# Weight conversions in 144 paced pieces, and attention's exponentials and bias products taken two units at a time

## The chip, the cores and the metric

The kernel runs as one program on all 8 cores of one Trainium2 chip. The cores share no data while it runs: each takes 4,096 of the 32,768 token positions (4 sequences of 8,192, two cores for each sequence) and recomputes keys and values of the 2,048 positions ahead of its own. The metric is the device time in microseconds of the slowest core, as a median over runs.

## The reference

One decoder layer on x of shape (4, 8192, 1024), in float32:

```
a = RMSNorm(x)
[u_pool | q | k | v] = a @ w_in                  # 1024 -> 512 + 3 * 512
A = pooling mixer: trailing means over 2/4/8/16 positions minus the token, a 128x128 map per group, a scale
B = 8 heads of 64: q, k normed; for (window, dilation) in (128,1), (512,4), (2048,16):
      p = exp(q.k + bias(distance));  num += p @ v;  den += sum(p)      # 128 queries against 256 keys
    B = num / den
h = x + concat(A, B) @ w_out
y = h + relu(RMSNorm(h) @ w_up)^2 @ w_down       # 1024 -> 4096 -> 1024
```

The scores are masked outside the window. The kernel writes exp(score + bias) as exp(score) times a table of exp(bias), with zeros where the mask is.

## The kernel before

Matmuls are bf16 with float32 sums, 512 positions (a block) at a time. Everything is planned in Python: `make_plan` writes one list of steps, and each engine's function (`pe`, `act`, `dve`, `pool`, `sp`) goes through the same list and issues its own part of each step. So the list's order is the order on every engine and on both DMA queues that matter: SP's (plain loads and stores) and POOL's (loads of x and whatever has to change type, since those go through POOL). An engine that waits holds up all that stands behind it in its own queue.

Three stages follow each other, overlapping at the seams.

**Projection**, 12 blocks. Blocks 0 to 3 give keys and values only; blocks 4 to 11 (`OWN_ORDER`, 16 groups of 8 matmuls each) give u, q, k and v. q and k are normed by a chain over PE, ACT, DVE or POOL and stored to DRAM (`qsc`, `ksc`) through a ring of five buffers `zs`, v is stored to `vsc`, the pooled part to `mixs`.

**Attention**, 2 chunks x 8 heads x 24 units = 384 units. A unit is 512 columns of scores: step S is four 128x128 matmuls into a PSUM bank (L839), an exponential on ACT to `PTr` (L988), the product with the bias table on DVE to `PT` (L1171), and step PV, the matmuls with v (L868, L877, L880). Units are planned two at a time: S of pair k, then PV of pair k-2. Two heads make 48 units and share the loads of K, Q and V (`KL`, `QL`, `VL1`, `VL2`), one buffer for V and two for K; a V load waits until the last PV that reads its buffer. After units 15 and 23 of a head come Ln and copies of the sums (`ON`, L997 and L1182), and after an odd head the final product (`OY`, L1002, L1189) and its store to `mixs`.

**MLP**: out projection (L889), norm, up (L902) and down (L911), 8 blocks. While `attention` plans units below `alone` = 204, no MLP matmul is between them; from there on MLP steps are spread between the units. The first MLP block needs `mixs` loaded to `mixb` (step `LM`, planned at unit 197), and its weights as bf16.

The weights come as float32. `convert` copies one 128x4096 part of w_out, w_up or w_down from DRAM to DRAM as bf16, 18 parts in all, on POOL's queue. `CONV_AT` puts 12 of them into blocks 4 to 11, one or two for each, and `attention` the other six at units 24, 48, ... 144. On POOL such a step is a single DMA and waits for nothing (L1274, L1276, L1278).

## Time and profile before

| | us |
|---|---|
| median of 3 runs (1721.97 to 1959.81) | 1730.71 |
| the profiled execution | 1722.68 |
| its span on the slowest core, core 0 | 1721.1 |
| spans of the other seven cores | 1705.2 to 1718.3 |

Busy shares of core 0: PE 90%, PEld (weight loads of PE) 47%, DVE 47%, ACT 41%, POOL 9%. In time the span divides like this: projection to about 404 us, attention alone from there to 613 us, where the first MLP matmul starts, attention and MLP together to about 1134 us, MLP alone to the end. In the page's 40 slices of 43 us PE is near full everywhere but in slices 1, 4, 8 and 10 to 15 (counted from 1). Matmul time from 643 us on is 1061 of 1078 us, at the full granted clock. What the 90% hides is the first 643 us: 483 us of matmul records, at a clock that falls to half in places.

### The profile page before, as it was taken

What the parts mean: (1) busy time and instruction counts of PE and PEld (TensorE: products, weight loads), DVE (VectorE), ACT (ScalarE), POOL (GpSimd) and SP (SyncE); (2) the same over time, 40 slices, a digit from 0 to 9 for tenths busy, and PEclk for the clock granted to TensorE, in tenths of its full rate; (3) what the DMA queues carried; (4) which work ended last, traced back from release to release, by engine and by line L of the source; (5) the groups of instructions that cost most, each with busy time, mean ns of one, the idle gap of its engine ahead of it and who ended that gap; (6) DMA issues with size and microseconds to landing.
All of it is one profiled execution on the core that took longest, in us unless ns stands there. A gap on an engine that the chain in (4) does not pass through costs nothing.

```text
span 1721.1 us, 31685 instructions; the slowest of 8 cores (1705.2 to 1721.1 us)
## 1 busy us (share of the span) xinstructions
PE 1544.1 (90%) x10101; PEld 804.9 (47%) x10256; DVE 810.6 (47%) x1329; ACT 697.8 (41%) x1197; POOL 147.4 (9%) x146
## 2 busy tenths in 40 slices
PE   3996999597376759999999999999999999999999
PEld 1443444244376635455555555554444444444444
DVE  2466775476377744544544554452332332333330
ACT  3655875466378724423532442341131131221220
POOL 1323442243000000000000000000000000000000
PEclk8999999898689879999999999999999999999999
DMA  9799889957967735756675765556765765756553
GB/s 181 173 185 171 128 145 192 197 116 124 118 185 219 211 93 187 216 180 201 198 221 155 240 198 155 181 178 181 214 195 169 231 181 172 227 177 184 171 159 117
DMA packets 167838, 306.57 MB, mean 178 GB/s; under 512 B 36608, under 2 KB 74624, under 8 KB 164800
## 3 DMA queue, kind: packets, MB, share of 16 engines
q1 hardware_dynamic: 161104, 272.61, 53.3%
q0 software_dynamic: 5280, 31.61, 14.3%
q8 instruction: 91, 1.49, 0.4%
q14 instruction: 67, 0.55, 0.1%
q10 hardware_dynamic: 1296, 0.31, 0.1%
HBM read 290.93 MB, written 64.01 MB: 206 GB/s over the span
## 4 chain that ended last, share of the span: by engine, by line
PE 79%; DMA 10%; SPq 3%; issue 3%; DVE 3%; ACT 2%; POOL 0%; DVEq 0%; ACTq 0%; POOLq 0%
PE ps L911 25%; PE ps L902 24%; PE ps L801 12%; PE ps L889 7%; PE ps L839 4%; DMA ksc<-arena 4%; DMA qsc<-arena 2%; PE ps L868 1%; PE ps L877 1%; DMA arena<-xT 1%; DMA arena<-vsc 1%; PE ps L774 1%; PE ps L880 1%; DMA mixs<-arena 1%; SPq L1356 1%
## 5 line engine op out<-in xcount | busy, mean ns | idle before, releaser
L911 PE MATMUL ps<-arena 128*128 128x512 bf16 x1996 | 452.3, 379 | 2.7
L902 PE MATMUL ps<-arena 128*128 128x512 bf16 x1990 | 446.4, 380 | 3.2 <-issue 0.2
L911 PEld LDWEIGHTS ps<-arena 128*128 128x128 bf16 x2048 | 199.0, 98 | 233.2 <-issue 0.6
L902 PEld LDWEIGHTS ps<-arena 128*128 128x128 bf16 x2048 | 199.0, 98 | 232.3 <-issue 2.4
L1022 ACT ACTIVATE arena<-ps 128x512 f32<-128x512 f32 x256 | 153.0, 597 | 348.6 <-PE ps L902 329.1
L1211 DVE TENSOR_TENSOR arena<-arena 128x512 bf16<-128x512 f32 x256 | 177.0, 693 | 247.9 <-ACT arena L1022 247.9
L801 PE MATMUL ps<-arena 128*128 128x512 bf16 (+1 forms) x1254 | 289.6, 380 | 4.4 <-DVE arena L1058 3.1
L988 ACT ACTIVATE arena<-ps 128x512 bf16<-128x512 f32 x384 | 203.4, 605 | 131.9 <-PE ps L839 101.2
L1171 DVE TENSOR_TENSOR arena<-arena 128x512 bf16<-128x512 bf16 x384 | 160.4, 429 | 156.3 <-ACT arena L988 89.2
L801 PEld LDWEIGHTS ps<-arena 128*128 128x128 bf16 x1280 | 124.8, 99 | 154.2 <-issue 13.4
L839 PE MATMUL ps<-arena 128*128 128x128 bf16 x1536 | 133.7, 233 | 34.4 <-DMA arena<-qsc 22.2
L1010 ACT ACTIVATE arena<-arena 128x512 f32<-128x512 f32 x64 | 40.3, 630 | 245.4 <-DVE arena L1195 206.4
L889 PE MATMUL ps<-arena 128*128 128x512 bf16 x498 | 122.0, 387 | 17.3 <-DMA arena<-mixs 14.1
L839 PEld LDWEIGHTS ps<-arena 128*128 128x128 bf16 x1536 | 106.7, 124 | 37.5 <-issue 36.5
L1195 DVE TENSOR_TENSOR arena<-ps,arena 128x512 f32<-128x512 f32 x64 | 44.2, 691 | 159.8 <-PE ps L889 159.7
L1216 DVE TENSOR_TENSOR arena<-ps,arena 128x512 f32<-128x512 f32 x64 | 44.1, 690 | 140.2 <-PE ps L911 140.2
L889 PEld LDWEIGHTS ps<-arena 128*128 128x128 bf16 x512 | 50.0, 99 | 77.3 <-issue 23.1
L1110 DVE TENSOR_TENSOR arena<-ps,arena 128x512 f32<-128x512 f32 x80 | 66.8, 838 | 27.1 <-PE ps L801 26.0
L877 PE MATMUL ps<-arena 128*128 128x64 bf16 x1024 | 47.7, 201 | 33.1 <-DMA arena<-vsc 16.0
L1252 POOL TENSOR_TENSOR arena<-arena 128x512 bf16<-128x512 f32 x48 | 65.8, 1379 | 133.5 <-ACT arena L961 102.9
L959 ACT ACTIVATE arena<-ps,small 128x512 f32<-128x512 f32 x80 | 54.5, 682 | 48.2 <-PE ps L807 26.1
L953 ACT ACTIVATE arena<-arena 128x512 bf16<-128x512 f32 x80 | 49.7, 622 | 55.4 <-DVE arena L1110 55.3
(71 smaller groups left out, 966.0 us busy)
## 6 DMA issues: line engine op xcount, KB each, us to landing
arena<-wup_bf SPq DMA_DIRECT2D x256, 256.0 KB, 3.2
arena<-wdn_bf SPq DMA_DIRECT2D x256, 256.0 KB, 2.9
arena<-xT SPq DMA_DIRECT2D x8, 2048.0 KB, 8.9
arena<-wo_bf SPq DMA_DIRECT2D x64, 256.0 KB, 3.3
out<-arena SPq DMA_DIRECT2D x64, 256.0 KB, 2.2
arena<-vsc SPq DMA_DIRECT2D x72, 192.0 KB, 5.2
arena<-vsc SPq DMA_DIRECT2D x16, 768.0 KB, 6.7
arena<-xT POOLq DMA_DIRECT2D x22, 512.0 KB, 12.3
```

The costliest lines, as they stand in the source:

```text
L801: t = e.matmul(o, lhsT=lhsT, rhs=rhs, start=kt == 0, stop=kt == 7)
L839: t = e.matmul(o, lhsT=lhsT, rhs=rhs, start=True, stop=True)
L877: t = e.matmul(o, lhsT=lhsT, rhs=x[:, :, par, :], start=first, stop=False, skip_group_check=True)
L889: t = e.matmul(bank(k["bank"]), lhsT=wring[k["wt"] % NW][:, j, :], rhs=mixb[:, j, :], start=j == 0, stop=j == 7)
L902: t = e.matmul(bank(k["bank"]), lhsT=wring[k["wt"] % NW][:, j, :], rhs=cT[:, j, :], start=j == 0, stop=j == 7)
L911: t = e.matmul(bank(k["bank"]), lhsT=wring[k["wt"] % NW][:, j, :], rhs=ffT[:, 8 * q + j, :], start=q + j == 0, stop=q == 3 and j == 7)
L988: e.activation(out=PTr[i % 4], in_=bank(b), func=AF.Exp).then_inc(S["mb%d" % b], 1)
L1022: e.activation(out=rl[k["u"] % 2], in_=bank(k["bank"]), func=AF.Relu).then_inc(S["mb%d" % k["bank"]], 1)
L1110: e.tensor_tensor(out=o, in0=x, in1=y, op=ALU.mult).then_inc(S["mb%d" % bk], 1)
L1171: e.tensor_tensor(out=PT[i % 4].rearrange("p (a b) -> p a b", a=2), in0=PTr[i % 4].rearrange("p (a b) -> p a b", a=2), in1=bass.AP(tab.ten ...
L1211: e.tensor_tensor(out=ffT[:, k["f"], :], in0=r, in1=r, op=ALU.mult).then_inc(S["ff"], 1)
L1252: e.tensor_tensor(out=zs[z % 5].rearrange("p (a r) -> p r a", r=4), in0=r4(raw[z % 4]), in1=r4(rsqk[z % 2]), op=ALU.mult).then_inc(S["z_mu ...
```

## The change

Four things are done.

1. Each conversion is cut into 8 pieces of 16 rows, 144 DMAs in all. `CONV_AT` puts 12 pieces into each of blocks 4 to 11, and `attention` one at every fourth unit from 8 to 196. On POOL each piece first waits until PE has finished the projection groups (`mm`) and the S steps (`sc`) planned so far.
2. Below `alone`, one exponential of 128x1024 reads two PSUM banks and writes a double buffer `PTr2`, and one product of 128x1024 writes `PT2`. A semaphore `wx` counts these exponentials, and later users of the banks wait for it. PV of either unit waits for the pair's product.
3. The loads of the first attention pair (and K of the second) are issued one at a time, at every third group from block 8 on, where they were issued together. What loads must wait for (`stores`) is recorded when the data's last store is planned (`P.stored`), where it was whatever had been planned when the load came up.
4. `alone` is 212, where it was 204, and the MLP steps are spread from 212 on.

The same bytes are moved and the same values computed.

```diff
-CONV_AT = {b: (2, 10) if b % 2 else (6,) for b in range(4, NBLK)}
+CONV_AT = {b: (1, 2, 3, 5, 6, 7, 9, 10, 11, 13, 14, 15) for b in range(4, NBLK)}
...
 def convert(P):
-    i = P.count("conv")
+    n = P.count("conv")
+    i, part = n // 8, n % 8
     P.bump("conv_o" if i < 2 else "conv_u" if i < 10 else "conv_d%d" % (i - 10), 16)
-    P.add("CONV", i=i)
+    P.add("CONV", i=i, part=part, mm=P.total["mm"], sc=P.total.get("sc", 0))
...
-        k["stores"] = {n: P.total[n] for n in ("zst0", "zst1", "zst2", "zst3", "zst4")}
+        k["stores"] = {n: P.stored[k["c"]][n] for n in ("zst0", "zst1", "zst2", "zst3", "zst4")}
...
-            bank = (2 + i) % 4 if i < alone else 2 + i % 2
-            use = P.bump("mb%d" % bank)
+            two = i < alone
+            bank = (2 + i) % 4 if two else 2 + i % 2
+            use = P.total.get("mb%d" % bank, 0) if two else P.bump("mb%d" % bank)
             P.bump("sc")
...
+            if two and i % 2:
+                P.wide[bank - 1] = P.wide[bank] = P.bump("wx") + 1
...
+            if i == 30:
+                P.stored[2] = dict(P.total)
...
             if b == 8 and i == 5:
                 assert not tab
-                for ld in [x for x in loads if x[0] == 0]:
-                    loads.remove(ld)
-                    emit_load(P, ld[1], ld[2])
+                P.stored[1] = dict(P.total)
+            if P.stored and i % 3 == 2 and loads[0][0] == 0:
+                ld = loads.pop(0)
+                emit_load(P, ld[1], ld[2])
...
-    fill += spread(items[:cut], 204, 386)
-    attention(P, pend, loads, fill, (24, 48, 72, 96, 120, 144), 204)
+    fill += spread(items[:cut], 212, 386)
+    attention(P, pend, loads, fill, tuple(range(8, 200, 4)), 212)
...
             elif kind == "S":                                            # pe
+                if k["wide"]:
+                    ew.wait_ge(S["wx"], k["wide"])
...
             elif kind == "PV":                                           # pe
-                ew.wait_ge(S["p_mul"], i + 1)
+                ew.wait_ge(S["p_mul"], k["pm"])
...
             elif kind == "S":                                            # act
                 i, b = k["i"], k["bank"]
+                if k["two"] and i % 2 == 0:
+                    continue
                 ew.wait_ge(S["sc"], i + 1)
...
-                if i >= 4:
-                    ew.wait_ge(S["p_mul"], i - 3)
-                e.activation(out=PTr[i % 4], in_=bank(b), func=AF.Exp).then_inc(S["mb%d" % b], 1)
+                if k["ptr_free"]:
+                    ew.wait_ge(S["p_mul"], k["ptr_free"])
+                if k["two"]:
+                    e.activation(out=PTr2[i // 2 % 2], in_=ps[:, (b - 1) * 512:(b + 1) * 512], func=AF.Exp).then_inc(S["wx"], 1)
+                else:
+                    e.activation(out=PTr[i % 4], in_=bank(b), func=AF.Exp).then_inc(S["mb%d" % b], 1)
...
+                if k["two"]:                                             # dve
+                    if i % 2 == 0:
+                        continue
+                    ew.wait_ge(S["wx"], i // 2 + 1)
+                    if i >= 4:
+                        ew.wait_ge(S["pv"], i - 3)
+                    e.tensor_tensor(out=PT2[i // 2 % 2].rearrange("p (a b) -> p a b", a=4),
...
             elif kind == "CONV":                                         # pool
-                i = k["i"]
+                ew.wait_ge(S["mm"], k["mm"])
+                if k["sc"]:
+                    ew.wait_ge(S["sc"], k["sc"])
+                i, rows = k["i"], slice(16 * k["part"], 16 * k["part"] + 16)
                 if i < 2:
-                    e.dma_start(out=wo_bf[i], in_=w_out[i]).then_inc(S["conv_o"], 16)
+                    e.dma_start(out=wo_bf[i, rows], in_=w_out[i, rows]).then_inc(S["conv_o"], 16)
```

How POOL's queue changes in a projection block is seen in block 5. Before, one conversion stands ahead of the window sums and one in them (each is one DMA of 32 rows of 16384 elements, as the compiler laid it out):

```order
L1274 DMA wo_bf<-w_out 32x16384
L1270 TENSOR_TENSOR arena<-arena 128x2x131 [waits w_a,w_b,u_pool]
L1270 TENSOR_TENSOR arena<-arena 128x2x131 [waits w_b]
L1270 TENSOR_TENSOR arena<-arena 128x2x2x131 [waits w_a,w_b,u_pool]
L1276 DMA wup_bf<-w_up 32x16384
L1270 TENSOR_TENSOR arena<-arena 128x2x2x131 [waits w_b]
L1270 TENSOR_TENSOR arena<-arena 128x8x130 [waits w_b]
L1270 TENSOR_TENSOR arena<-arena 128x4x128 [waits w_b]
L1252 TENSOR_TENSOR arena<-arena 128x4x128 [waits k_rs,zst3]
```

With the change, the same place (window sums are L1313 there, the k products L1295):

```order
L1320 DMA wo_bf<-w_out 16x4096 [waits mm] x3
L1322 DMA wup_bf<-w_up 16x4096 [waits mm]
L1313 TENSOR_TENSOR arena<-arena 128x2x131 [waits w_a,w_b,u_pool]
L1313 TENSOR_TENSOR arena<-arena 128x2x131 [waits w_b]
L1322 DMA wup_bf<-w_up 16x4096 [waits mm] x2
L1313 TENSOR_TENSOR arena<-arena 128x2x2x131 [waits w_a,w_b,u_pool]
L1322 DMA wup_bf<-w_up 16x4096 [waits mm]
L1313 TENSOR_TENSOR arena<-arena 128x2x2x131 [waits w_b]
L1322 DMA wup_bf<-w_up 16x4096 [waits mm]
L1313 TENSOR_TENSOR arena<-arena 128x8x130 [waits w_b]
L1313 TENSOR_TENSOR arena<-arena 128x4x128 [waits w_b]
L1322 DMA wup_bf<-w_up 16x4096 [waits mm]
```

Twelve small DMAs with a wait each have come between POOL's other work of a block. At the end of the queue, the last k products were followed by six conversions without a wait, and are now followed by 48 pieces that wait for S steps (`sc`):

```order
L1295 TENSOR_TENSOR arena<-arena 128x4x128 [waits k_rs,zst3]
L1295 TENSOR_TENSOR arena<-arena 128x4x128 [waits k_rs,zst4]
L1324 DMA wdn_bf<-w_down 16x4096 [waits sc] x48
```

On SP's queue, the loads of the first pair stood together in block 8:

```order
L1305 DMA qsc<-arena 128x512 [waits z_mul_q]
L1326 DMA arena<-ksc 128x4096 [waits t_exp,zst0,zst1,zst2,zst3,zst4]
L1335 DMA arena<-qsc 64x2048 [waits q_zero]
L1355 DMA arena<-vsc 128x192 [waits vst0,vst1]
L1356 DMA arena<-vsc 128x768
L1355 DMA arena<-vsc 128x4x192
L1356 DMA arena<-vsc 128x768
```

Now stores of q, k and the pooled part stand between them:

```order
L1372 DMA arena<-ksc 128x4096 [waits t_exp,zst0,zst1,zst2,zst3,zst4]
L1351 DMA qsc<-arena 128x512 [waits z_mul_q]
L1381 DMA arena<-qsc 64x2048 [waits q_zero]
L1355 DMA mixs<-arena 128x512 [waits mb1]
L1351 DMA qsc<-arena 128x512 [waits z_mul_q]
L1355 DMA mixs<-arena 128x512 [waits mb3]
L1351 DMA qsc<-arena 128x512 [waits z_mul_q]
L1401 DMA arena<-vsc 128x192 [waits vst0,vst1]
L1402 DMA arena<-vsc 128x768
```

Some 60 rows later the first load inside attention, Q of head 2, waited for all stores of k and now waits for none of them. Before:

```order
L1305 DMA ksc<-arena 128x512 [waits z_mul_k]
L1335 DMA arena<-qsc 64x2048 [waits zst0,zst1,zst2,zst3,zst4,sc]
L1355 DMA arena<-vsc 128x192 [waits vst0,vst1,pv]
```

With the change:

```order
L1351 DMA ksc<-arena 128x512 [waits z_mul_k]
L1381 DMA arena<-qsc 64x2048 [waits sc]
L1401 DMA arena<-vsc 128x192 [waits pv]
```

## Rows read from the trace of the kernel before

**Rows 1.** Windows of core 0: length, busy time by engine, granted clock, DMA share, GB/s.
```profile
140.00:170.00 30.00, 19.51 (x89) 8.47 (x87) 15.41 (x20) 17.84 (x37) 7.03 (x9) 0.95 0.99 180
170.00:263.00 93.00, 89.77 (x399) 40.60 (x409) 66.10 (x89) 71.11 (x113) 41.82 (x39) 0.96 0.86 143
292.00:316.00 24.00, 9.67 (x45) 4.21 (x43) 2.48 (x3) 2.77 (x5) 1.73 (x4) 0.81 0.98 253
404.00:487.50 83.50, 37.13 (x578) 34.73 (x580) 34.09 (x69) 41.69 (x79) 6.91 (x9) 0.71 0.92 146
596.00:612.90 16.90, 4.00 (x56) 3.81 (x58) 4.00 (x10) 2.90 (x6) 0.00 (x0) 0.64 0.66 193
643.00:1721.00 1078.00, 1061.23 (x6261) 527.07 (x6380) 433.49 (x699) 311.57 (x542) 0.00 (x0) 1.00 0.62 187
```
**Rows 2.** Windows of line L839, the S matmuls, four for a unit.
```profile
404.00:487.50 83.50, 23.64 (x232) 18.81 (x232) 0.71 0.92 146
487.50:521.80 34.30, 16.56 (x192) 13.00 (x192) 0.95 0.53 152
487.50:596.00 108.50, 50.02 (x576) 39.56 (x576) 0.92 0.67 198
```
**Rows 3.** The chain that ended last, in order of time: start, length, what.
```profile
140.20 29.71 DMA ksc<-arena
...
263.05 17.84 DMA qsc<-arena
...
292.15 11.00 SPq L1356
...
305.49 9.83 DMA qsc<-arena
...
413.60 34.20 DMA ksc<-arena
...
556.72 6.96 DMA arena<-vsc
...
596.85 9.82 DMA mixs<-arena
606.80 5.55 DMA arena<-mixs
```
**Rows 4.** POOL's timeline: start, length, instructions, idle before and releaser in brackets.
```profile
190.74 1.36 POOL L1252 TENSOR_TENSOR arena<-arena 128x512 bf16<-128x512 f32 x1 [2.81 <-ACT arena L961]
...
222.72 1.36 POOL L1252 TENSOR_TENSOR arena<-arena 128x512 bf16<-128x512 f32 x1 [2.54 <-ACT arena L961]
...
413.36 2.99 POOL L1278 DMA_DIRECT2D wdn_bf<-w_down  x6
```
**Rows 5.** DMA of 404 to 475 us: queues, then issues with median us to landing.
```profile
q0 software_dynamic: 295, 6.29, 79.4%
...
wdn_bf<-w_down POOLq DMA_DIRECT2D x6, 1024.0 KB, 38.2
...
arena<-qsc SPq DMA_DIRECT2D x1, 256.0 KB, 26.3
```
**Rows 6.** Lines by form: busy us, mean ns, idle before; two from 487.5:521.8, one whole-run.
```profile
L988 ACT ACTIVATE arena<-ps 128x512 bf16<-128x512 f32 x48 | 24.7, 625 | 4.5 <-DVE arena L1171 4.0 <-PE ps L839 0.4
L1171 DVE TENSOR_TENSOR arena<-arena 128x512 bf16<-128x512 bf16 x48 | 19.7, 426 | 4.4 <-PE ps L880 1.2 <-PE ps L868 0.8 <-ACT arena L988 0.6
...
L939 ACT ACTIVATE arena<-arena 128x1024 bf16<-128x1024 bf16 x48 | 49.3, 1042 | 7.6 <-DMA arena<-xT 7.5
```
**Rows 7.** ACT's timeline, merged: 16 exponentials back to back.
```profile
501.33 7.95 ACT L988 ACTIVATE arena<-ps 128x512 bf16<-128x512 f32 x16
```
**Rows 8.** The chain again, near 525 us: a pair's S step at either clock.
```profile
522.78 0.85 PE ps L839 x8
...
528.76 0.45 PE ps L839 x8
```

50 lines of the change are left out of this document (36 added, 14 removed).

## The prediction, written before the changed kernel ran

> **What bounds the kernel now.** I read the windows by stage first, to find where PE is not the bound, then the chain of waits inside those stretches, then the DMA queues there, and last the forms of the two operations that get wider.
>
> From 643 us to the end PE has 1061 us of matmuls in 1078 us at the full clock [rows 1]. Nothing of the change makes that work smaller, except that eight attention units leave it. So the gain or loss must come from before that.
>
> In the projection PE computes a block in 32 us when nothing disturbs it: the same k product of two successive blocks starts at 190.74 and 222.72 [rows 4]. Two stretches lose time: from 140 to 170 us PE works 19.5 of 30 us, from 292 to 316 us 9.7 of 24 [rows 1], together 24.8 us. In both the DMA share is 0.98 or more, and the chain goes over stores of 128 KB that take 29.7, 17.8 and 9.8 us, and once over an issue on SP's queue that takes 11.0 us [rows 3]. The buffers of the ring `zs` come free only with these stores, so the norm chain stops.
>
> The attention stage without MLP lasts 208.9 us, from 404 to 612.9. It has two parts. The first 58 units (232 S matmuls) take 83.5 us, the next 144 (576) take 108.5 us, and 48 of these take only 34.3 us, 0.715 us for a unit, V waits included [rows 2]. The slow part begins where POOL, having no wait in front of them, issues the six last conversions within 3 us at 413.36 [rows 4]. They have the queue q0 busy for 79.4% of 71 us, 56.4 us or 9.4 us for each, and land 38 us after issue at the median; Q for the second head needs 26.3 us beside them [rows 5], and a last store of k 34.2 us [rows 3]. The stage's end is a wait too: the store of `mixs` and its load back, 9.8 and 5.5 us [rows 3], stand before the first MLP matmul.
>
> In the good stretch ACT is nearest to the bound: 48 exponentials with 24.7 us of busy time and only 4.5 us idle before them in 34.3 us [rows 6], the rest being Ln and the other functions. PE needs 0.45 us for the S steps of a pair at the full clock, 0.85 at the low one [rows 8], and PV about as much.
>
> **The change part by part**, against the profiled execution's 1722.7 us. The median of the runs shown, 1730.7, is 8 us above it and the lowest run 0.7 below, so I forecast on the scale of 1722.7.
>
> 1. *Projection, pieces and single loads.* The same bytes move, 1.5 conversions for each block, but no store has a whole conversion in front of it, and the 11 loads of the first pair are spread over some two blocks. Lost time is 24.8 us; none of it comes back if the DMA engines are simply full, all of it if the order was the fault. Their share is 0.86 for the 93 us after 170, where PE works 90 us [rows 1], so at the work's usual density they have room: I take 20. The other side is POOL's queue: 84 more issues at 2.99/6 = 0.5 us each [rows 4] are 42 us over 256 us, and each waits for the group just planned. POOL's k product idles 2.5 to 2.8 us before it starts [rows 4], so an issue or two hide there. Ends: +42 and -25; taken **-20**.
>
> 2. *No flood at the start of attention.* 58 units at 0.715 us are 41.4 us instead of 83.5: **-42**. The Q load of head 2 also loses its wait for k's last store. This is the term I am surest of, as the 34.3 us stretch shows the same units with the same loads in a quiet queue. Ends: -42, and -20 if half the flood's delay only moves to later pairs.
>
> 3. *The conversions where they now stand.* The 56.4 us of DMA time do not go away; they lie under all 212 units, one piece for four units. The stage's whole DMA time is 0.92 x 83.5 + 0.67 x 108.5 + 0.66 x 16.9 = 161 us [rows 1, 2], the conversions among it. Without this part the stage would be 208.9 - 42 - 6 = 161 us, an engine share of 1.0; at the 0.92 of the flooded stretch the work needs 175 us. V has one buffer, so a late load shows: 7.0 us did at 556.72 with no conversion near [rows 3]. Between 0 (the share of 0.99 of 140 to 170 us holds [rows 1]) and +26 (the stage paced by DMA at 0.86) I take **+10**: about 171 us.
>
> 4. *Wide exponential and product.* Sixteen exponentials take 7.95 us back to back, 0.497 each [rows 7]. No row has the wide form out of PSUM; the nearest is the square of 128x1024 at 1042 ns [rows 6]. Against 625 ns for 512 columns that is 417 ns for the second half, so the pair costs 0.497 + 0.417 = 0.91 instead of 0.99: 1.9 us for 48 units. At 1042 ns without overlap it would lose 1.2 us. On DVE two products of 426 ns [rows 6] become one between 0.70 and 0.85: up to 3.6 us for 48 units, on an engine that is second. Against that, the exponential starts only when both units' S are done, and PV only when both products are. PE runs two pairs ahead, S(k), PV(k-2), S(k+1), PV(k-1): 1.4 us between a pair's S and the next S in its banks, against 1.04 plus the signals; it hides, narrowly. For 4.4 times 48 units: ends -16 and +5, taken **-6**.
>
> 5. *212 instead of 204.* The wait before the first MLP matmul gets eight more units over it, 5.7 us at 0.715; they cost the stage as much, so it does not change while the wait is there. Afterwards eight units are missing in a stage that PE bounds: 8 x 0.45 = **-4**. If the `mixs` store lands in less than its 9.8 us, up to -6 more.
>
> Sum: -20 - 42 + 10 - 6 - 4 = -62, so **1661 us**; I say 1660.
>
> Two rules of the Trainium skill bear on parts 1 and 3. The six conversions held a 256 KB load up for 26.3 us [rows 5]. DMA: Bandwidth & Descriptors, Queues, rings and completion order, says that a DMA engine switches between queues only at a packet's end; the packets of q0 were 21 KB on average [rows 5], so by that rule smaller rows free the stores and loads more than their bytes suggest, the losses of part 1 go entirely and part 3 costs nothing: 1722.7 - 25 - 42 - 6 - 4 = 1646.
>
> The same page speaks against the change, in Anatomy of one DMA: every DMA on this path has a fixed part of about 2.0 us whatever its size. An estimate from it, 126 more DMAs of 2.0 us, is 252 us, mostly overlapped if pieces are in flight together; exposed, it would undo every gain. No row here shows a small conversion, and rival three below is priced without it.
>
> **The rivals.**
>
> *Better than forecast, 1632.* Nothing but order was wrong: part 1 gives 25, part 3 nothing, part 4 its 16, part 5 8: -91. For it: the quiet 34.3 us had a share of only 0.53 [rows 2]. Against: part 3's arithmetic, a share near 1.
>
> *DMA is the bound, 1697.* The engines were full in both projection stretches (0.99, 0.98) because of their work, so part 1 gives nothing; the attention stage takes 161/0.86 = 187 us, 22 less than now; part 5 gives 4. For it: 0.92 in the flooded stretch was with little loaded for attention. Against: at that same 0.86 PE ran 90 of 93 us.
>
> *POOL's queue becomes late, 1701.* The waits for `mm` and 84 issues stand before the window sums and k products; PE's later groups wait for the pooled part's matmul and for `zs`. Part 1 turns from -20 to +20, with the rest as forecast. For it: up to four pieces in a row ahead of window sums. Against: POOL was busy 42 of 93 us [rows 1], and these pieces wait for groups that its own work mostly follows anyhow.
>
> *Slower, 1755.* PE's clock stays at its low level through the stage: a pair's S then takes 0.85 us [rows 8], PV the same, 1.7 us, more than the 1.43 us that a pair takes now, and the chain exponential, product, PV is no longer hidden: with 0.6 us of it visible, 106 pairs x 2.3 = 244 us, 35 more than 208.9, and the projection gives nothing. It decides from 2.0 us for a pair (208.9/106). For it: the granted clock was 0.71 over the stretch with waits [rows 1], S ran at the low clock right after the V wait that ends at 521.8 [rows 8], and wide operations make PE wait less often but longer. Against: 0.95 in the good stretch [rows 2], which had as many units waiting on ACT.
>
> That the change doesn't do what it says is not among them: the order shows 48 pieces behind a wait and half as many exponentials.
>
> **How the numbers follow.** Forecast (1645 to 1680) 0.52, better 0.20, DMA-bound 0.16, POOL late 0.07, slower 0.05. Range 1622 to 1705: it reaches over most of the better case and both middle rivals, leaving out perhaps 0.07 below and 0.10 above. A measurement of this kernel tells 2% from no change, 34 us: faster means below 1688. That is nearly all of the first two and a third of the next two, 0.80; within 2% 0.15; slower 0.05.
>
> **What would show it.** Part 1: k products 32 us apart through all of blocks 4 to 11, attention starting near 384 us, stores of `zs` landing within 10 us. Part 2: the first 48 units in 35 to 40 us, no wait over 10 us on `qsc`. Part 3: DMA share above 0.85 through the stage, waits on V of 5 us for each pair, the stage at about 171 us. Part 4: a wide exponential near 1.03 us and the product near 0.70. Part 5: the first MLP matmul near 555 us with a wait of some 7 us before it, and 1105 us from there to the end. Wrong it would be most of all if PE's granted clock in the stage were below 0.8, or if POOL's products came later than the groups they belong to.

## The result and the profile after

| | before | changed |
|---|---|---|
| median of 6 runs each, same chip | 1727.82 | 1712.05 |
| range | 1721.97 to 1959.81 | 1706.52 to 1714.71 |
| ratio of comparable runs | | 0.992 (95%: 0.9896 to 0.9945) |
| ratio on a second chip | | 0.9887 (0.9848 to 0.9927) |

The change saves about 1%: real, but within the 2% that counts as no change, and 52 us above the forecast of 1660. (On the forecast's own scale, profiled execution against profiled execution, it is 1706.52 after 1722.68: 16 us gained where 62 were forecast.) In some executions the cores of one die, sometimes of both, run some per cent longer at a lower granted clock; the ratios and the profiles shown leave these out, and a kernel with too few others has no ratio here.

The spans are 1684.5 to 1704.9 us. Core 6 is the slowest, so every view of the changed kernel below is of core 6. The page's slices show PE dense from slice 16 on, the DMA share at 7 to 9 in slices 1 to 13 but one, and POOL's queue (q0) at 14% of the span:

```profile
PE   3997999798766779899899999999999999999999
...
DMA  9889789885899647557644765666766755766553
...
q0 software_dynamic: 9024, 31.62, 14.0%
```

The forms of exponential (L1018 wide, L1020 narrow) and product (L1206 wide, L1214 narrow) in part 5 of the page; the mean lengths before were 625 and 426 ns in the quiet stretch [rows 6]:

```profile
L1020 ACT ACTIVATE arena<-ps 128x512 bf16<-128x512 f32 x172 | 93.1, 593 | 97.2 <-PE ps L862 90.0
...
L1018 ACT ACTIVATE arena<-ps 128x1024 bf16<-128x1024 f32 x106 | 106.2, 1023 | 38.3 <-PE ps L862 36.7
...
L1214 DVE TENSOR_TENSOR arena<-arena 128x512 bf16<-128x512 bf16 x172 | 71.9, 424 | 85.4 <-ACT arena L1020 77.9
L1206 DVE TENSOR_TENSOR arena<-arena 128x1024 bf16<-128x1024 bf16 x106 | 74.1, 701 | 55.3 <-ACT arena L1018 41.6
```

Successive exponentials overlap in time, so what a pair costs ACT is read from a back-to-back group of three wide ones in ACT's timeline, and not from the mean length:

```profile
445.68 3.00 ACT L1018 ACTIVATE arena<-ps 128x1024 bf16<-128x1024 f32 x3 [0.35 <-PE ps L862]
```

That is 1.00 us for a pair. Sixteen narrow ones took 7.95 us [rows 7], 0.99 us for a pair: on ACT the wide form saves nothing when work is at hand.

The windows by stage, columns as in [rows 1]. The first four together are attention before the first MLP matmul; in them 56, 46, 48 and 64 units are done (224, 184, 192 and 256 S matmuls). The fifth is attention with MLP, the last MLP alone:

```profile
396.00:437.00 41.00, 31.79 (x567) 28.57 (x568) 25.52 (x36) 36.87 (x46) 9.93 (x15) 0.92 0.62 130
437.00:472.00 35.00, 26.38 (x497) 23.97 (x495) 25.32 (x36) 29.34 (x36) 5.84 (x12) 0.95 0.90 186
472.00:518.00 46.00, 30.05 (x509) 27.31 (x505) 26.94 (x38) 31.30 (x38) 5.84 (x12) 0.84 0.96 212
518.00:579.00 61.00, 39.46 (x704) 35.84 (x704) 35.88 (x50) 39.83 (x48) 5.84 (x12) 0.84 0.88 237
579.00:1117.00 538.00, 509.01 (x3725) 272.65 (x3726) 254.89 (x436) 202.94 (x361) 0.00 (x0) 0.96 0.59 179
1117.00:1704.90 587.90, 583.76 (x2726) 264.92 (x2723) 193.17 (x284) 115.22 (x191) 0.00 (x0) 1.00 0.62 183
```

Where the first 58 units took 83.5 us [rows 2], 56 now take 41.0 and, in the mean of the 8 cores, 58 take 46.7 where they took 82.0. But the DMA share then rises to 0.88 to 0.96, and the chain of waits (start, length, what) shows what became late:

```profile
138.46 33.16 DMA ksc<-arena
...
264.22 13.94 DMA qsc<-arena
...
287.15 26.71 DMA ksc<-arena
...
436.61 4.22 DMA arena<-vsc
...
471.22 8.75 DMA arena<-vsc
...
517.48 12.31 DMA arena<-vsc
...
565.78 7.63 DMA mixs<-arena
573.53 5.42 DMA arena<-mixs
...
675.82 6.58 DMA mixs<-arena
682.52 5.53 DMA arena<-mixs
...
833.67 6.14 DMA mixs<-arena
839.88 5.38 DMA arena<-mixs
```

Two stores of k still hold up the projection. V is later with each pair (4.2, 8.8, 12.3 us). And PE waits on `mixs` twice more at 676 and 834 us, after MLP has begun.

The slowest core is not the same one in each profile, so the stages are compared as means over the 8 cores of each profiled execution: the first S matmul; the stage from there to the first MLP matmul (called the attention stage); the mixed stage from there to the last S matmul; and the tail. Three profiles of the changed kernel show the scatter: single differences under some 4 us mean little.

| us, mean of 8 cores | first S | attention stage | mixed | tail | mean span |
|---|---|---|---|---|---|
| before | 400.5 | 205.3 | 520.2 | 587.5 | 1713.6 |
| changed | 386.6 | 186.2 | 536.2 | 587.9 | 1696.8 |
| changed, second (e9_changed_again) | 388.3 | 189.7 | 534.1 | 587.9 | 1699.9 |
| changed, third (e16_changed_third) | 384.6 | 187.3 | 532.4 | 587.7 | 1692.0 |

So 14 and 19 us are gained before the MLP starts and 12 to 16 us are given back after it, where the forecast had a gain of 4. Among the single steps that is the largest miss; the attention stage, 19 us shorter where 38 were forecast, is the other.

### The profile page after: what moved, and what is told of

Read it like the earlier page. It is cut to its first block, busy times and chain, and to the rows that moved or that the text cites. A ratio compares the mean times of both kernels' runs of the same rounds, so it can differ in the third digit from the quotient of the medians.

```text
span 1704.9 us, 31259 instructions; the slowest of 8 cores (1684.5 to 1704.9 us)
## 1 busy us (share of the span) xinstructions
PE 1561.6 (92%) x10256; PEld 805.2 (47%) x10256; DVE 803.7 (47%) x1223; ACT 694.2 (41%) x1091; POOL 207.9 (12%) x272
## 4 chain that ended last, share of the span: by engine, by line
PE 80%; DMA 9%; DVE 4%; ACT 3%; issue 2%; SPq 1%; POOL 0%; DVEq 0%; ACTq 0%; POOLq 0%
PE ps L938 26%; PE ps L929 25%; PE ps L818 12%; PE ps L914 7%; PE ps L862 4%; DMA ksc<-arena 4%; DMA arena<-vsc 1%; ACT arena L1018 1%; DMA arena<-xT 1%; PE ps L900 1%; PE ps L891 1%; PE ps L791 1%; PE ps L903 1%; DMA mixs<-arena 1%; DMA arena<-mixs 1%
## 5 line engine op out<-in xcount | busy, mean ns | idle before, releaser
L938 PE MATMUL ps<-arena 128*128 128x512 bf16 x2048 | 459.9, 381 | 0.0
L929 PE MATMUL ps<-arena 128*128 128x512 bf16 x2048 | 451.4, 380 | 0.0
L818 PE MATMUL ps<-arena 128*128 128x512 bf16 (+1 forms) x1280 | 293.6, 381 | 3.1 <-DVE arena L1090 3.1
L914 PE MATMUL ps<-arena 128*128 128x512 bf16 x512 | 126.4, 393 | 18.4 <-DMA arena<-mixs 17.5
L1020 ACT ACTIVATE arena<-ps 128x512 bf16<-128x512 f32 x172 | 93.1, 593 | 97.2 <-PE ps L862 90.0
L1018 ACT ACTIVATE arena<-ps 128x1024 bf16<-128x1024 f32 x106 | 106.2, 1023 | 38.3 <-PE ps L862 36.7
L1214 DVE TENSOR_TENSOR arena<-arena 128x512 bf16<-128x512 bf16 x172 | 71.9, 424 | 85.4 <-ACT arena L1020 77.9
L1206 DVE TENSOR_TENSOR arena<-arena 128x1024 bf16<-128x1024 bf16 x106 | 74.1, 701 | 55.3 <-ACT arena L1018 41.6
L914 PEld LDWEIGHTS ps<-arena 128*128 128x128 bf16 x512 | 50.7, 100 | 81.5 <-issue 27.5
L1295 POOL TENSOR_TENSOR arena<-arena 128x512 bf16<-128x512 f32 x48 | 65.5, 1368 | 78.9 <-ACT arena L988 64.9
```

The costliest lines, as they stand in the source:

```text
L818: t = e.matmul(o, lhsT=lhsT, rhs=rhs, start=kt == 0, stop=kt == 7)
L914: t = e.matmul(bank(k["bank"]), lhsT=wring[k["wt"] % NW][:, j, :], rhs=mixb[:, j, :], start=j == 0, stop=j == 7)
L929: t = e.matmul(bank(k["bank"]), lhsT=wring[k["wt"] % NW][:, j, :], rhs=cT[:, j, :], start=j == 0, stop=j == 7)
L938: t = e.matmul(bank(k["bank"]), lhsT=wring[k["wt"] % NW][:, j, :], rhs=ffT[:, 8 * q + j, :], start=q + j == 0, stop=q == 3 and j == 7)
L1018: e.activation(out=PTr2[i // 2 % 2], in_=ps[:, (b - 1) * 512:(b + 1) * 512], func=AF.Exp).then_inc(S["wx"], 1)
L1020: e.activation(out=PTr[i % 4], in_=bank(b), func=AF.Exp).then_inc(S["mb%d" % b], 1)
```

## The experiments

### Where the mixed stage lost 16 us

PE's longest waits in the mixed stage (engine, line waited for: total us, times, longest), core 0 before from 614 to 1134 us, then core 6 of the changed kernel from 580 to 1117. L889/L914 is the out projection, L895/L922 the norm:

```profile
PE ps L895 <- DVE arena L1038: 5.0, 4, 2.6
PE ps L880 <- DVE arena L1171: 4.2, 1, 4.2
...
PE ps L889 <- DMA arena<-mixs: 1.5, 2, 1.1
```
```profile
PE ps L914 <- DMA arena<-mixs: 12.8, 2, 7.5
PE ps L922 <- DVE arena L1070: 9.0, 4, 3.2
PE ps L903 <- DVE arena L1214: 4.2, 1, 4.2
```

The load of `mixb` for block B+1 (`LM`) is planned in the middle of block B's up matmuls, and waits for every store of chunk outputs (`yst`) planned so far, also those of chunk 2, which blocks 1 to 3 don't need. With the MLP spread from unit 212, the loads for blocks 1 and 2 are planned at units 242.6 and 292.2, just behind the ends of head pairs at 240 and 288, whose last stores have just been issued; from 204 they stood at 236 and 287.9, ahead of them. So the load waits for a fresh store, and PE for both: 6.58 + 5.53 us at 676, 6.14 + 5.38 at 834 in the chain above.

**e2_alone204**, the changed kernel with one number put back:

```diff
-    fill += spread(items[:cut], 212, 386)
-    attention(P, pend, loads, fill, tuple(range(8, 200, 4)), 212)
+    fill += spread(items[:cut], 204, 386)
+    attention(P, pend, loads, fill, tuple(range(8, 200, 4)), 204)
```

> The changed kernel with alone back at 204 and the MLP steps spread from 204. Theory A: the two loads of mixb meet the stores as they did before, the mixed stage loses 12 us less, but the first MLP matmul waits some 5 us longer for its own load, so 6 to 12 us less than the changed kernel, 1700 to 1706. Rival B (212 itself is worth what was forecast, 4 us): 2 to 6 us more than the changed kernel.

Measured: 1696.25 us, ratio to before 0.9852 (0.9782 to 0.9922). First S 384.5, attention stage 186.2, mixed 519.5. The mixed stage is back at its old length, and the attention stage lost nothing: eight units less or more did not move its end. Item 4 of the change costs all of the 12 to 16 us. More comes back than was expected of this run. Every other profile here says the same: with the spread from 212 the mixed stage is 532 to 536 us, whatever else is changed but the wait of `LM`, and from 204 it is 518 to 521.

**e1_lm_snap**, the spread left at 212, but the loads of blocks 1 to 3 wait only for stores planned up to unit 203:

```diff
-    P.add("LM", B=B, stores={n: P.total[n] for n in ("ust0", "ust1", "ust2", "ust3", "yst0", "yst1")},
+    P.add("LM", B=B, stores={n: (P.mixed if 0 < B < 4 else P.total)[n] for n in ("ust0", "ust1", "ust2", "ust3", "yst0", "yst1")},
...
-    fill = [(1, early), ... (197, joined)]
+    fill = [(1, early), ... (197, joined), (203, lambda: setattr(P, "mixed", dict(P.total)))]
```

> The changed kernel, but the loads of mixb for MLP blocks 1 to 3 wait for the stores planned by unit 203 (all of chunk 1's, which is what they read) instead of every store planned so far. Theory A (the changed spread puts two of these loads right behind a fresh store of chunk 2, and PE waits about 13 us for them, with a clock dip behind): 12 to 18 us less than the changed kernel, 1694 to 1700 us where that has 1712, and PE's waits on arena<-mixs in the mixed stage under 4 us. Rival B (the mixed stage is slower because more MLP work stands between fewer units, and the clock dips for it): within 4 us of the changed kernel.

Measured: median 1715.18 us (1693.02 to 1884.06), 1693.02 for the profiled one. First S 380.9, attention stage 184.9, mixed 525.6: against the three profiles of the changed kernel 7 to 11 of the 12 to 16 us come back. The total lies in the range expected, but PE's waits on `mixs` did not fall under 4 us: on core 2, the slowest, PE still waits 4.6 us at 682 and 3.1 us at 836. The load no longer waits for the fresh store to land, but it stands right behind it in SP's queue, and so is issued as late as before and moves beside it. Core 2, SP's timeline, then the chain:

```profile
672.22 0.32 SPq L1408 DMA_DIRECT2D mixs<-arena  x1
672.63 0.66 SPq L1420 DMA_DIRECT2D arena<-mixs  x1
```
```profile
672.63 8.97 DMA arena<-mixs
```

Beside this the norm's wait stays at 9.0 us, where e2_alone204 has 5.2 (slowest cores); that the norm is planned at another place among the units is the likely reason and was not tested by itself. So the place of the load is the cause, shown from both sides: its wait for stores that it doesn't need is the larger part of the cost, its place in the queue a smaller one.

### What the conversions cost

**e3_no_att_conv**:

```diff
-    attention(P, pend, loads, fill, tuple(range(8, 200, 4)), 212)
+    attention(P, pend, loads, fill, (), 212)
...
-                    ew.wait_ge(S["conv_d%d" % m], 128)
-                    src = wdn_bf[m].rearrange("a b -> (a b)")[q * 131072:(q + 1) * 131072]
+                    ew.wait_ge(S["conv_u"], 1024)
+                    src = wup_bf[m].rearrange("a b -> (a b)")[q * 131072:(q + 1) * 131072]
```

This kernel leaves out the last 48 pieces and reads w_up's bf16 copy in place of w_down's, at the same sizes; its output is not the layer's.

> The changed kernel without its 48 last pieces: they are left out, and the w_down tiles are read from the bf16 copy of w_up, at the same sizes. Theory A (in the attention stage without MLP the DMA engines are the bound, and the V loads come late for it): the DMA share of that stage falls from 0.85 to about 0.6, each V wait from 4 to 12 us to under 5, the stage from 183 to about 160 us, the total by 20 to 25 us, 1687 to 1692. Rival B (the V waits come from the order on SP's queue, where V loads stand behind the product's stores): waits and stage within 5 us of the changed kernel.

Measured: 1683.42 us, 0.9775 (0.9722 to 0.9827). Attention stage 168.0, not quite the 160 that was expected, against 186.2, and its DMA share 0.60 against 0.84. So the 48 pieces cost 18 us where they stand, not the 10 of the forecast. PE's waits on V are the larger part of it: 24 us in the mean of the 8 cores with the pieces and 12 without, and in the chain of core 6 the three V loads shrink from 4.22, 8.75 and 12.31 us to

```profile
428.94 2.58 DMA arena<-vsc
...
460.98 5.50 DMA arena<-vsc
...
498.96 6.93 DMA arena<-vsc
```

The pieces' price in DMA time (changed kernel, 396 to 579 us: queue, packets, MB, share; then issues with KB and median us to landing):

```profile
q0 software_dynamic: 1629, 6.66, 26.6%
...
wdn_bf<-w_down POOLq DMA_DIRECT2D x48, 128.0 KB, 5.6
```

26.6% of 183 us is 48.7 us, 1.01 us of all 16 engines for a piece; whole, the six took 56.4 us [rows 5], 1.17 us for each eighth. The work did not go away.

**e7_paced_whole** (whole conversions, but each waits like a piece, at units 8, 40, ... 168) and **e8_unpaced_pieces** (144 pieces, no wait) take the two halves of part 1 apart:

```diff
-CONV_AT = {b: (1, 2, 3, 5, 6, 7, 9, 10, 11, 13, 14, 15) for b in range(4, NBLK)}
+CONV_AT = {b: (2, 10) if b % 2 else (6,) for b in range(4, NBLK)}
...
-    i, part = n // 8, n % 8
+    i, part = n, 0
```
```diff
-                ew.wait_ge(S["mm"], k["mm"])
-                if k["sc"]:
-                    ew.wait_ge(S["sc"], k["sc"])
```

> The changed kernel with 18 whole conversions where it has 144 pieces: the twelve of the projection at their old places, the six of attention at units 8, 40, 72, 104, 136 and 168, each with the waits on mm and sc. Theory A (what the change gained in the stage came from pacing, not from small pieces, because the bytes take the same DMA time): stage 184 to 192 us, S starting within 5 us of the changed kernel's 386.6. Rival B (a whole conversion holds the other queue up at packet borders, and only pieces cure that): stage over 196 us, S starting at 395 to 401.

> The changed kernel with its 144 pieces issued without the waits on mm and sc, so that POOL issues the last 48 at once when its last k product is done. Theory A (pacing is what counts): stage of 195 to 210 us, the first 58 units taking over 65 us. Rival B (size is what counts): stage within 4 us of the changed kernel's 186.2.

Measured: e7 1725.84 us in its one run; first S 385.2, attention stage 191.7. But its cores 0 and 1 were disturbed: their granted clock was 0.82 from 172 to 300 us, in the projection, where cores 3, 4 and 6 had 1.00, and they ended 19 to 43 us behind the others. The other six cores alone give 378.4 and 190.5. e8 1736.18 at best; first S 388.3, attention stage 201.4, with the flood back (its DMA from 390 to 480 us, and the longest wait of its chain, on V):

```profile
q0 software_dynamic: 1746, 7.20, 65.1%
...
wdn_bf<-w_down POOLq DMA_DIRECT2D x55, 128.0 KB, 21.4
```
```profile
453.46 32.41 DMA arena<-vsc
```

The wait is worth 12 to 15 us of the attention stage (201.4 against 186.2 to 189.7). The small size is worth 4 us at most (190.5), which is scatter. In the projection the whole conversions even look better than the pieces: the six undisturbed cores of e7 reach the first S at 378.4 us, where three profiles of the changed kernel have 384.6 to 388.3, and they take less engine time when they start spread out (core 4, 378 to 565 us):

```profile
q0 software_dynamic: 288, 6.29, 20.8%
```

That is 38.9 us for six, 0.81 us for each eighth. But e7 was run once, so that small pieces cost something in the projection is a hint and no more. It is when a transfer starts that counts, and no run shows a gain from its being small.

### The projection: one half of its loss came from the loads, the other never left

The length of a block is read from POOL's k products, as in [rows 4]: the time from block 4's first k product to block 5's, and from there to block 11's. All are means of 8 cores:

| us | block 5 | to block 11 | first S |
|---|---|---|---|
| before | 48.1 | 212.5 | 400.5 |
| changed (three profiles) | 47.8, 48.6, 48.6 | 198.7, 199.6, 195.7 | 386.6, 388.3, 384.6 |
| e14_old_loads | 47.9 | 212.3 | 399.6 |
| e10_shift | 36.9 | 200.6 | 377.1 |
| e13_none_in_proj | 36.7 | 190.0 | 365.2 |

**e14_old_loads** issues the eleven loads of the first pair together again, and every load waits for all stores planned so far, as before:

```diff
-        k["stores"] = {n: P.stored[k["c"]][n] for n in ("zst0", "zst1", "zst2", "zst3", "zst4")}
+        k["stores"] = {n: P.total[n] for n in ("zst0", "zst1", "zst2", "zst3", "zst4")}
...
-                P.stored[1] = dict(P.total)
-            if P.stored and i % 3 == 2 and loads[0][0] == 0:
-                ld = loads.pop(0)
-                emit_load(P, ld[1], ld[2])
+                for ld in [x for x in loads if x[0] == 0]:
+                    loads.remove(ld)
+                    emit_load(P, ld[1], ld[2])
```

> The changed kernel with the eleven loads of the first pair issued together in block 8 again, and their waits as in the kernel before. Theory A, the forecast's second half of part 1 (the single loads gave the gain): the first score matmul comes at 397 to 402 us in the mean over the cores. Theory B, the paced pieces gave it: it stays at 385 to 390. The first 56 units: Q of the second head waits for the last stores of k again, so 45 to 60 us where they took 41.

Measured: 1719.5 us in its one run; first S 399.6. One row of its chain, in the middle of eleven issues on SP's queue, is the 11.00 us of [rows 3] come back:

```profile
290.39 11.67 SPq L1399
```

So the single loads gave the whole gain of the projection, 13 us, and cutting the conversions gave none there; e7, which has the single loads and whole conversions, agrees. Behind the first S, 56 units still take 41 us, where 45 to 60 were expected: Q's wait for k's last stores cost nothing in a quiet queue, and the gain of step 2 is the conversions' alone.

**e13_none_in_proj** moves all 144 pieces under attention:

```diff
-CONV_AT = {b: (1, 2, 3, 5, 6, 7, 9, 10, 11, 13, 14, 15) for b in range(4, NBLK)}
+CONV_AT = {}
...
-        if idx in conv_at:
+        for _ in range(conv_at.count(idx)):
             convert(P)
```

> The changed kernel with all 144 pieces moved out of the projection: two are planned at every pair of units from 2 to 144. Mean over the cores of the first score matmul (386.6 in the changed kernel, 400.5 in the one before). Theory A, the conversions cause all the time lost in the projection: 7 blocks at 32 us with nothing lost put it 33 us earlier, at 350 to 358. Theory B, q and k stores and the loads of the first pair fill the DMA engines by themselves around block 8: 365 to 375. Theory C, the conversions are not the cause: above 380. The attention stage before the first MLP matmul, 186.2 now with 48 pieces, would have 144 under 144 units and be 210 to 240 us under every theory.

Measured: 1794.86 us in its one run. Its first windows, slowest core, columns as in [rows 1]; the last is a stretch of its attention stage:

```profile
100.00:130.00 30.00, 29.12 (x157) 14.40 (x160) 22.32 (x43) 14.35 (x21) 6.69 (x7) 0.94 0.79 159
140.00:172.00 32.00, 29.04 (x125) 12.74 (x126) 24.44 (x30) 27.08 (x57) 12.76 (x11) 0.95 0.38 91
170.00:263.00 93.00, 92.53 (x424) 42.07 (x432) 68.22 (x92) 70.45 (x106) 39.17 (x36) 1.00 0.49 124
280.00:320.00 40.00, 39.79 (x183) 18.12 (x186) 29.63 (x39) 27.84 (x41) 14.43 (x12) 1.00 0.71 193
370.00:610.00 240.00, 97.82 (x1589) 91.09 (x1589) 77.89 (x108) 95.76 (x114) 71.94 (x146) 0.69 0.95 152
```

PE has 39.8 of 40 us in the stretch where it had 9.7 of 24 before [rows 1]. First S is 365.2, so 21 us of the changed kernel's projection are the conversions' doing, 11 in block 5 and 9 behind it. By its number it is the edge of theory B. By its mechanism it is A: no block but block 5 loses anything behind block 4, so other traffic alone does not fill the engines around block 8. What A overrated is the loss that there was to win: the seven blocks of the changed kernel take 246.5 us in sum, 22.5 more than 7 of 32 us, and not 33 more. But the 96 pieces are not free elsewhere: the attention stage grows by 115 us, to 300.8, where 210 to 240 was expected under every theory. PE waits 110 us for V there (core 4), where the changed kernel has 20 (core 6).

**e10_shift** keeps 96 pieces in the projection, but none in block 4 and four in block 8:

```diff
-CONV_AT = {b: (1, 2, 3, 5, 6, 7, 9, 10, 11, 13, 14, 15) for b in range(4, NBLK)}
+CONV_AT = {5: tuple(range(1, 13)), 6: tuple(range(16)), 7: tuple(range(16)), 8: (1, 3, 5, 7),
+           9: tuple(range(16)), 10: tuple(range(16)), 11: tuple(range(16))}
```

> The changed kernel with its 96 projection pieces moved off the two blocks that lose time: none in block 4, 12 in block 5, 4 in block 8, 16 in each of 6, 7, 9, 10 and 11. Theory A (the stores come late there because the DMA engines are full of the blocks' own transfers and the conversions: table loads in block 4, first attention loads in block 8): the two waits on stores of k (33.2 and 26.7 us landing in the changed kernel) shrink to under 20 us each, and S starts 6 to 12 us earlier, at 375 to 380. Rival B (the stores wait for what stands ahead of them on SP's own queue, whatever POOL does): S starts within 3 us of the changed kernel.

> The changed kernel once more, unedited, to see how far stage lengths repeat and to stand on the same chip as the next three. Expected: S starting at 383 to 390, stage 184 to 189, mixed stage 534 to 538 us as means over the cores, ratio to the kernel before 0.988 to 0.994.

Measured: e10_shift 1694.44 us for the profiled execution; e9_changed_again, on the same chip, a median of 1703.9. First S 377.1 against 388.3: block 5 gives back 11 to 12 us, all that it can. Behind it nothing is won: the loss only moves, from the interval behind block 8's products (38.6 us in the changed kernel, 31.8 here) to the next (33.5, and 38.4 here) and, by some 3 us, to the one ahead of block 7's. Nor did the stores get short, though that was expected: the chain has one of 21, one of 26 and one of 29 us, at 193, 217 and 297 us. From 100 to 130 us, just ahead of block 5's loss, the DMA share is 0.79 without any piece (e13, above), and 0.43 from 172 to 204 us, so there is more room for pieces in blocks 6 and 7 than ahead of 140 us; blocks 9 and 10, where the loads of the first pair still run, have no room for 16. (The stage of e9_changed_again, 189.7, lies just above the 184 to 189 that was expected of it.)

### What the wide operations are worth

**e4_no_wide** is the changed kernel with one exponential and one product for each unit; **e6_wide_only** the kernel before with the wide ones; **e11_best1_wide** and e5_best1 (below) differ in this alone.

```diff
-            two = i < alone
-            bank = (2 + i) % 4 if two else 2 + i % 2
+            two = False
+            bank = (2 + i) % 4 if i < alone else 2 + i % 2
```

> The changed kernel with the exponentials and products one unit at a time again, everything else as changed. Theory A (widening is worth the 0.08 us of a pair on ACT and what is saved on DVE, partly hidden by the DMA-bound stage): 0 to 8 us more than the changed kernel. Rival B (a pair's longer chain costs more than it saves): 3 to 10 us less than the changed kernel.

> The kernel before with the wide exponential and product alone: 18 whole conversions without waits, loads together, alone 204. Theory A (widening lengthens a pair's chain by more than it saves, 4 us in the stage as the changed kernel without it showed): stage of 206 to 212 us as a mean over the cores where the kernel before has 205.3, the rest as before. Rival B (it saves 6 us as forecast): 198 to 201 us.

> The fastest version so far (alone 204, mixb loads earlier and with chunk 1's stores only) but with the wide operations. Theory A (widening costs 3 to 5 us in the stage without MLP): stage 184 to 187 us, total 3 to 6 us above the version without it. Rival B (what the one comparison of stages showed was scatter): stage within 2 us of 181.4.

Measured, attention stage: without wide operations 182.1 (e4), with them 184.9 and 186.2 on the same chip (e1, e2); 181.4 (e5) against 187.5 (e11, another chip). On the kernel before, where the flood dominates: 203.9 with (e6, 1734.69 us in its one run, four cores at a clock of about 0.95), which is neither the 206 to 212 nor the 198 to 201 that was expected, against 205.3. Ratios: e4 0.9872 (0.9828 to 0.9917), the changed kernel 0.992 and 0.9887; e11 0.9787 (0.9748 to 0.9826), e5 0.9761 (0.9708 to 0.9813): the intervals overlap each time. Single comparisons are near the scatter, but all profiles with paced pieces line up: the stage is 180.9 to 182.4 us in the four narrow kernels (e4, e5, e12, e15) and 184.9 to 189.7 in the eight wide ones that are the changed kernel, e1, e2, e10, e11 and e14. So the wide operations cost about 5 us of the stage (4 to 8 where kernels differ in this alone), and that they gain 6 is excluded; in the time of the whole kernel this is too small to tell.

The waits from 410 to 560 us show a difference of pattern. First e11_best1_wide, then e5_best1, the slowest core of each:

```profile
ACT arena L1018 <- PE ps L862: 33.6, 30, 8.8
...
DVE arena L1206 <- ACT arena L1018: 25.2, 52, 1.4
PE ps L900 <- DMA arena<-vsc: 20.6, 4, 8.3
...
PE ps L862 <- ACT arena L1018: 8.7, 11, 1.0
```
```profile
ACT arena L1020 <- DVE arena L1214: 30.9, 11, 9.6
PE ps L900 <- DMA arena<-vsc: 25.5, 4, 9.9
...
PE ps L862 <- ACT arena L1020: 5.0, 7, 0.9
```

Narrow, ACT waits 11 times, behind DVE, and the longest of these is as long as a V wait. Wide, ACT waits for S matmuls 30 times and DVE for ACT 52 times. ACT saves nothing by it (1.00 us for a pair back to back, 0.99 narrow, as shown above), DVE some 0.14 us for a pair (one product of 0.70 us for two of 0.42). But ACT has to wait for both units' S before it starts, and DVE and PE in turn for both. That this chain is the cause of the loss is read from the pattern, not tested by itself.

### The best version

**e5_best1**: the spread from 204, the `LM` wait cut as in e1, `LM` planned at the eighth up matmul instead of the 28th (not for block 4), no wide operations.

```diff
-        if B < 7 and m == 28:
+        if B < 7 and m == (28 if B == 3 else 8):
             load_mix(P, B + 1)
```

> The changed kernel with alone and the spread back at 204, operations one unit at a time, the loads of mixb for blocks 1 to 3 waiting for chunk 1's stores only, and all mixb loads but that of block 4 planned at up tile 8 where it was 28. Theory A (the three costs found so far add up): stage without MLP about 182 us, mixed stage 505 to 512 us (519.5 less what two waits on mixb cost before), total near 0.975 of the kernel before, about 1685 us. Rival B (the mixed stage is bound by PE's own work and the clock, not by these waits): mixed stage 518 to 522, total 0.983.

Measured: 1679.87 us, 0.9761 (0.9708 to 0.9813). First S 380.1, attention stage 181.4, mixed 517.7. PE's waits in the mixed stage, slowest core, from 562 us on:

```profile
PE ps L914 <- DMA arena<-mixs: 12.0, 1, 12.0
PE ps L922 <- DVE arena L1070: 5.0, 4, 2.6
```

The one wait on `mixs` left is the first, at the seam. All later ones are gone, yet the mixed stage is only 1.8 us shorter than in e2, so the theory that hoped for 505 to 512 us falls: with the waits gone, PE's own work sets that stage (504 us of matmul records in 518, mean of the 8 cores).

**e12_best2** and **e15_best2_again** add the placement of e10_shift:

> The fastest version so far with its projection pieces moved as in the shifted one. Theory A: 6 to 12 us less than that version, ratio 0.970 to 0.973 to the kernel before. Rival B: within 3 us of it, 0.976.

> The best version with the pieces moved away from blocks 4 and 8, timed again since its first series had too few comparable runs. Theory A (the 3.6 us that its projection was earlier than the other best version's is real): ratio to the kernel before 0.970 to 0.976. Theory B (no more than scatter between executions): 0.976 to 0.980.

Measured: e12 median 1737.61 us (1673.08 to 1865.47), 1678.41 for the profiled execution, first S 376.5; e15 1674.28 us, **0.9721 (0.9685 to 0.9758)**, first S 375.1, stages 180.9 and 517.7. This is 2.8% faster than the kernel before. Against the changed kernel, by the ratios to the kernel before (0.992 and 0.9887), it is 1.7 to 2.0% faster, at the edge of what counts as a difference. e16_changed_third, run beside e15 for the scatter alone, gave 1705.5 us for the profiled execution:

> The changed kernel itself once more, beside the first two on the same chip, for the scatter of the stage times: first score matmul 386 to 389 us, stage 186 to 190, the part with attention and MLP together 534 to 536.

Its first S (384.6) and mixed stage (532.4) lie 1.4 and 1.6 us below what was expected: the scatter is wider than the first two profiles showed.

## Why the prediction was wrong

| step | forecast | measured, mean of 8 cores | |
|---|---|---|---|
| 1 projection | -20 | -14 | pieces 0, single loads -13 |
| 2 no flood | -42 | -35: 58 units 46.7 us instead of 82.0 | nearly right |
| 3 conversions under the stage | +10 | +18 (e3) | too small |
| 4 wide operations | -6 | +4 to +8 (e4, e11) | wrong sign |
| 5 212 instead of 204 | -4 | +12 to +16 | wrong sign, largest miss |

Steps 2 to 4 together forecast an attention stage 38 us shorter, 171; it became 19 us shorter, 186.

**Step 1** priced the projection by order: stores behind whole conversions. The size of the transfer in front was not what held them. Its loss of 24.8 us was also too small, as it counted PE's idle time in two windows: by the k products the seven blocks took 260.6 us before, 36.6 more than 7 of 32 us, and 246.5 after. With pieces a store of k still took 33.2 us at 138 and 26.7 at 287, against 29.7 and 17.8 before [rows 3]; e14 shows the pieces giving nothing, and e13 that leaving the conversions out gives 21 us more. The half of the step on the 11 us issue on SP's queue and the loads was right. The prediction also weighed a rule of the Trainium skill (DMA: Bandwidth & Descriptors, Queues, rings and completion order), that an engine changes queues only at a packet's end. The runs speak against what it drew from it, 1646 us with all losses gone: q0's packets fell from 21 KB to 4 KB (6.66 MB in 1629, attention stage), and the loss of block 5 stayed until the pieces were moved. The Trainium skill also gives each DMA on this path a fixed part of about 2.0 us (DMA: Bandwidth & Descriptors, Anatomy of one DMA). It did not show in the attention stage: 48 DMAs where there were 6 came with no longer a stage (186 to 190 us, 190.5 in e7). In the projection, where 96 pieces stand for 12 conversions, some cost of the number is not excluded, as e7 started attention earlier.

**Step 2** came out nearly as read from the quiet stretch [rows 2]; part of the missing 7 us is step 3's, as 58 units take 44.0 us in e3, without pieces beside them. Its cause is the wait: in e8, pieces without it, the first 56 units take 73.0 us, and 76.6 before.

**Step 3** had the right warning, 161 us of DMA time under 161 us of stage, and then took a value near its better end. The stage took 186 at a share of 0.84: the rival "DMA is the bound" had said 187 for it, by the mechanism that e3 bears out, though its other half, no gain in the projection, was wrong. (By the number alone the rival on POOL's queue, 1701, was nearer to 1712 than its 1697, and its mechanism didn't happen.) The prediction did say that V has one buffer, but took a share of DMA time as the price. A V load starts when the last PV is done, and its length beside a full queue (4.2, 8.8, 12.3 us on the path, 2.6, 5.5, 6.9 without pieces) is added, not averaged. The forecast had 5 us for a pair.

**Step 4** had the lengths right, 1.03 and 0.70 us forecast, 1.023 and 0.701 measured, and two things wrong. It took 0.91 us for a wide pair on ACT against 0.99, and it is 1.00 back to back: there was nothing to win on the engine nearest to the bound, only 0.14 us for a pair on DVE. And it said that the later start "hides, narrowly"; by the pattern of e11's waits it doesn't. The Trainium skill (Advanced Engine Details and Errata, TRN2 Errata) advises large tiles, of 512 or 1024 elements, against the bubble between instructions. Between these two sizes the trace shows it on DVE (two at 0.42 us of busy time, one at 0.70) and not on ACT, and the stage got none of it.

**Step 5** counted PE's work (eight units fewer after the seam) and never asked where the steps that are spread would land. The step moved with `alone` was not only MLP matmuls: the `mixs` loads, each with a wait on stores, went with them. That was the step which failed most: its -4 was +12 to +16, by waits on loads and norms in the stage that it took as PE's work alone. Its own sentence on the end of the attention stage was right: 186.2 in e2 and in the changed kernel.

**The rivals.** POOL late did not happen: between block 5 and block 8 the k products came 32.0 to 32.1 us apart. The slow clock did not either: 0.84 to 0.95 through the stage. The case "better" would have needed step 3 at nothing. With DMA bound at 1697, its gain of 4 for part 5 taken away and the 12 to 16 us of step 5 put on top, one is at 1713 to 1717, near the measured 1712, and by luck, as the gain of step 1 and the loss of step 4 are not in it. The range, 1622 to 1705, took in the first but held no mechanism at all for the second, whose ends were taken as -4 and -10. e2_alone204, the changed kernel without that term, took 1696 and is inside it.

## What to carry to other kernels

When a constant that spreads or shifts work is changed, go through every step that moves with it and look at what each waits for at its new place: here one number moved a load behind a store that it didn't need, and cost more than two other edits were worth. Background transfers have to be priced by the engine time that they take beside the foreground, and placed where the DMA share is low; pacing them paid here (12 to 15 us), cutting them smaller did not. Whether a wider operation is cheaper for its own engine is read from instructions back to back, not from their mean length, and even then it pays only where that engine is the bound and its inputs are ready together.

## What was not expected of the hardware

- A 128 KB store landed no sooner beside a queue of small transfers than beside one of large ones (33.2 us in the changed kernel, 29.7 before), and block 5's loss of 16 us stayed the same to 0.5 us in three profiles; it shrank to 5 us when the pieces were moved (36.9 us for the block).
- 96 pieces cost the projection 21 us and the attention stage, when they are added to its 48, 115 us (300.8 against 186.2). That is 1.2 us for each further piece, with one for every unit, where the DMA share is 0.95 and one buffer of V stands in the path, and 0.2 us in the projection.
- PE's granted clock was higher where PE waited less: 0.71 in the flooded stretch [rows 1], 0.92 in nearly the same units now. In the mixed stage, where the waits on `mixs` and the norm grew, it was 0.96 (core 6) against 0.98 before (core 0, 614 to 1134 us), and PE's busy time 509.0 us against 501.6, though eight units fewer were in it. Over the 8 cores the effect is smaller: of the 16 us that the stage grew, 13.6 are idle time of PE (30.3 us, 16.7 before), and its busy time is 506.1 us (504.9 and 504.0 in the other two profiles), 503.7 before, where eight units fewer should have taken 4 off by the forecast's own price. So the waits are most of the loss, and the lower clock's part is an estimated 4 to 6 us. Row of the kernel before, core 0:

```profile
614.00:1134.00 520.00, 501.55 (x3753) 273.50 (x3820) 259.51 (x447) 208.53 (x373) 0.00 (x0) 0.98 0.62 186
```
